# V projection of the attention pairs: once feature-major, then transposed into the even and odd tiles

## The edit

V is projected like Q and K, in blocks of 512 tokens, into a new bf16 buffer `VT` (features by tokens), with evictions alternating between ScalarE and VectorE. TensorE then transposes `VT` in groups of up to four tiles of 128 tokens into banks 6 and 7, once from offset 0 for `Ve` and, for latent tokens, once from offset 64 for `Vo`; two copies per group put the two heads into place. Every transpose names all of `VT` as its input, so it waits for the last block written.

```diff
--- before.py
+++ after.py
@@ -706,18 +706,32 @@
             proj_fm(bk, bkey, w, wk, 384, b * BS, BS)
             act(gs[:, sl], bk[:, 0:BS], AF.Silu, [bkey], ["gs"])
 
-        def vproj(dst, dkey, i, t0):
+        VT = LA.bf16(T)
+        for b in range(NBk):
+            sl = slice(b * BS, (b + 1) * BS)
             bk, bkey = nb("proj", [0, 1])
-            for k in range(8):
-                mm(bk[:, 0:128], hT[:, k, t0:t0 + 128], w[:, k, 256:384], k == 0, k == 7, [wk, "hT"], [bkey])
-            eng_ = "act" if bkey[1] == 0 else "dve"
-            cp(dst[:, i, 0, 0:64], bk[:, 0:64], [bkey], [(dkey, i, 0)], eng=eng_)
-            cp(dst[:, i, 1, 64:128], bk[:, 64:128], [bkey], [(dkey, i, 1)], eng=eng_)
-        for i in range(NT):
-            vproj(Ve, "Ve", i, i * 128)
+            proj_fm(bk, bkey, w, wk, 256, b * BS, BS)
+            if bkey[1] == 0:
+                act(VT[:, sl], bk[:, 0:BS], AF.Identity, [bkey], ["VT"])
+            else:
+                cp(VT[:, sl], bk[:, 0:BS], [bkey], ["VT"])
+
+        def vtrans(dst, dname, ntile, off):
+            for g0 in range(0, ntile, 4):
+                ng = min(4, ntile - g0)
+                bt, btkey = nb("tp", [6, 7])
+                btb = bt.bitcast(BF16)
+                for j in range(ng):
+                    t0 = off + (g0 + j) * 128
+                    tr(btb[:, j * 128:(j + 1) * 128], VT[:, t0:t0 + 128], ident_b, ["VT", "cbf"], [btkey])
+                src3 = btb[:, 0:ng * 128].rearrange("p (j m) -> p j m", m=128)
+                eng_ = "act" if btkey[1] == 6 else "dve"
+                cp(dst[:, g0:g0 + ng, 0, 0:64], src3[:, :, 0:64], [btkey], [(dname, g0 + j, 0) for j in range(ng)], eng=eng_)
+                cp(dst[:, g0:g0 + ng, 1, 64:128], src3[:, :, 64:128], [btkey], [(dname, g0 + j, 1) for j in range(ng)], eng=eng_)
+
+        vtrans(Ve, "Ve", NT, 0)
         if sample:
-            for i in range(NT - 1):
-                vproj(Vo, "Vo", i, 64 + i * 128)
+            vtrans(Vo, "Vo", NT - 1, 64)
         if sample:
             bt, btkey = nb("tp", [6])
             btb = bt.bitcast(BF16)
```

## The program it belongs to

```python
parts = jnp.split(h @ w_in, np.cumsum(EVEN_SPLITS)[:-1].tolist(), axis=-1)
q_a, z_f, z_b, v_a, g_a, q_b, k_b, v_b, g_b = parts
...
qh, kh, vh = (split_heads(t, H_B) for t in (q_b, k_b, v_b))
if ctx_kv is None:
    o_b = context_attention(qh, kh, vh)                  # prompts
else:
    o_b = neighbourhood_attention(qh, kh, vh, ctx_kv[0], ctx_kv[1], rel_bias)   # latent tokens
```

## Where the time went without the edit

| | |
|---|---|
| median of 2 runs | 2994.42 us (2984.07 to 3004.78) |
| the profiled execution's own time | 2997.03 us |
| its span (slowest of 8 cores) | 2995.5 us |
| TensorE busy | 1626.1 us, 54% |
| ScalarE busy | 1384.8 us, 46% |
| VectorE busy | 1228.0 us, 41% |
| GpSimd busy | 357.0 us, 12% |
| share of the chain that ended last | PE 34%, ACT 21%, DVE 18%, DMA 14%, issue 10% |

### Its profile

One profiled execution on the slowest core, in us unless ns is written; L12 is line 12 of the kernel. 1 busy time (PEld: TensorE's weight loads), 2 busy tenths in 40 slices (PEclk: granted clock), 3 DMA queues, 4 the chain that ended last, 5 costly groups with the idle time before them and its releaser, 6 DMA issues.

```text
span 2995.5 us, 36443 instructions; the slowest of 8 cores (2953.8 to 2995.5 us)
## 1 busy us (share of the span) xinstructions
PE 1626.1 (54%) x9360; PEld 782.3 (26%) x9360; DVE 1228.0 (41%) x2471; ACT 1384.8 (46%) x3180; POOL 357.0 (12%) x252
## 2 busy tenths in 40 slices
PE   2245657666669888884653454442453554444422
PEld 1132324233235455452321111110111222111100
DVE  2245536363552342443435555454332433113751
ACT  0166658575664453552345544444113654323740
POOL 1000000000001101100003333322001000100320
PEclk9566575656656656565766666665775565566556
DMA  7850010101001202003330000101334222345334
GB/s 125 149 99 1 7 15 2 20 2 17 1 9 22 29 2 29 15 2 113 140 64 7 7 7 7 11 4 49 119 113 77 26 26 28 29 92 116 32 82 52
DMA packets 172521, 130.65 MB, mean 44 GB/s; under 512 B 135456, under 2 KB 152992, under 8 KB 172064
## 3 DMA queue, kind: packets, MB, share of 16 engines
q0 software_dynamic: 135296, 44.57, 14.1%
q1 hardware_dynamic: 37024, 83.75, 9.0%
HBM read 146.64 MB, written 26.23 MB: 58 GB/s over the span
## 4 chain that ended last, share of the span: by engine, by line
PE 34%; ACT 21%; DVE 18%; DMA 14%; issue 10%; POOL 1%; DVEq 1%; ACTq 0%; SPq 0%; POOLq 0%
PE bank L247 33%; ACT phase L260 11%; DVE phase L263 6%; ACT phase L276 5%; ACT L260 5%; DVE phase L272 4%; DMA persist<-w_in_e 3%; DMA phase<-w_mod 2%; DVE phase L287 2%; DMA persist<-xall 2%; DMA persist<-xres 2%; DVE persist L263 1%; DMA phase<-w_out_e 1%; DMA phase<-w_out_o 1%; DVE phase L269 1%
## 5 line engine op out<-in xcount | busy, mean ns | idle before, releaser
L247 PE MATMUL bank<-persist 128*128 128x128 bf16 (+1 forms) x3744 | 757.5, 372 | 322.1 <-ACT phase L260 156.2
L247 PE MATMUL bank<-phase 64*128 64x64 bf16 (+7 forms) x4448 | 599.0, 261 | 459.2 <-ACT phase L276 185.0
L247 PEld LDWEIGHTS bank<-persist 128*128 128x128 bf16 x3744 | 353.0, 115 | 720.3 <-issue 667.9
L247 PEld LDWEIGHTS bank<-phase 128*128 128x128 bf16 (+2 forms) x4448 | 310.3, 113 | 747.1 <-issue 636.5
L263 DVE TENSOR_TENSOR phase<-phase 128x1024 f32<-128x1024 f32 (+4 forms) x180 | 227.0, 1261 | 411.2 <-ACT phase L260 331.2
L247 PE MATMUL bank<-phase,persist 128*128 128x512 bf16 (+1 forms) x680 | 225.4, 497 | 313.2 <-DVE phase L263 147.2
L276 ACT ACTIVATE phase<-phase 128x128 bf16<-128x128 f32 (+3 forms) x704 | 210.9, 354 | 290.5 <-DVE phase L272 242.1
L276 ACT ACTIVATE phase<-bank 128x128 f32<-128x128 f32 (+3 forms) x988 | 217.4, 286 | 216.4 <-PE bank L247 157.8
L260 ACT ACTIVATE phase<-phase 128x256 bf16<-128x256 f32 (+6 forms) x464 | 243.3, 540 | 147.5 <-DVE phase L263 77.9
L260 ACT ACTIVATE phase<-persist 128x1024 f32<-128x1024 f32 x60 | 63.5, 1058 | 518.2 <-DVE persist L263 382.9
L260 ACT ACT_TABLE_LOAD x168 | 215.5, 1283 | 154.8 <-PE bank L247 123.6
(11 more groups left out here) (41 smaller groups left out, 863.5 us busy)
## 6 DMA issues: line engine op xcount, KB each, us to landing
persist<-xall SPq DMA_DIRECT2D x20, 1024.0 KB, 6.9
persist<-w_in_e POOLq DMA_DIRECT2D x72, 256.0 KB, 4.4
phase<-w_mod POOLq DMA_DIRECT2D x12, 1024.0 KB, 17.8
xres<-persist SPq DMA_DIRECT2D x10, 1024.0 KB, 4.9
persist<-xres SPq DMA_DIRECT2D x10, 1024.0 KB, 7.0
y_all<-persist SPq DMA_DIRECT2D x10, 1024.0 KB, 4.9
persist<-w_in_o POOLq DMA_DIRECT2D x32, 256.0 KB, 4.5
phase<-w_out_e SPq DMA_DIRECT2D x16, 512.0 KB, 4.8
```

The lines of the kernel that those rows point to most:

```text
L247: P.op("pe", lambda e: e.matmul(out, lhsT=lhsT, rhs=rhs, start=start, stop=stop, **kw), r, w)
```

## Measured

New time over old: 0.9904, so faster.

The changed kernel takes 2954.25 us (median of 18 runs) where the kernel before, measured beside it, takes 2980.43 us (median of 17). The ratio is 0.9904, with a 95% interval of 0.9874 to 0.9933: about 29 us less. Nine of the 18 runs took 2939 to 2948 us and nine 2961 to 2986 us, the longer ones with a lower granted clock on the cores of one die, so the median lies in the gap between the two.

The account below looks back on a forecast made before the run. The prediction took TensorE to bound the latent V stretch and GpSimd's fill to be on the path in the first three prompt pairs. 2994.4 - 21 (latent) - 11 (prompt) = 2962 us, range 2940 to 2985 us.

Parts of the forecast that it names:

- the old stage: Latent pairs, V tiles as pairs of 16 short matmuls until the context-key transposes: 20.1 us in all, evictions hidden.
- the new stage: Latent pairs after the change: four blocks, one exposed eviction, then eight groups of transposes with copies, 14.8 us in sum.
- What bound the latent V stage: Stretch around the V projection in the four latent pairs: claimed bound by TensorE, with evictions hidden.
- the open eviction: Latent pairs, after the four blocks: one exposed eviction, estimated 0.8 us, because transposes wait for the last part of VT.
- Four blocks: Latent V projection after the change: four blocks of wide matmuls at 2.1 us each, 8.4 us.
- the eight groups of transposes and copies: Latent pairs, after the eviction: groups of four transposes with two copies each, 1.4 us for every two groups, 5.6 us.
- The gain of a latent pair: Latent V stage falls from 20.1 to 14.8 us: 5.3 us saved a pair, 21 us in four.
- The prompt pairs: First three prompt pairs, path through GpSimd's fill of Ve: about 5 us less if VectorE copies, 2.5 if ScalarE; 11 us.
- The fourth pair, forecast to stay: Last prompt pair: without the wait for GpSimd's fill, so no gain claimed.
- The way to a slower kernel: New latent V stretch: PE's clock drops, blocks take twice 2.1 us, kernel about 3006 us; slower by over 2% given 0.02.

## Review

### Why the prediction was right in its total and wrong in its reason

**The time.** Forecast were 32 us less; measured were about 29 us (ratio 0.9904, 0.9874 to 0.9933). The median of before came out 14 us lower when it was taken again, 2980.43 for 2994.42 us, so the measured 2954.25 us lies 8 us under the forecast of 2962 us though the gain was a little smaller.

A wrong reason did not spoil the number because the sum did not use it: the old stage entered with its length as read from the trace, 20.1 us (20.2 by its own rows), and only the new stage was added up from parts. For that difference it does not matter what bound the old stage. In part the total was lucky: the latent gain was 13.8 us on the slowest core and 25.2 us on a core at the full clock, and the forecast of 21 us, four times the first pair of one core, lies between them.

**What bound the latent V stage: wrong.** The prediction said that TensorE's work bound it, with the copies hidden. The main cause of the gain is another: the old stage ran 31 small tiles of V through two PSUM banks (the buffers that matmuls write to), and each tile waited until the copies had emptied its bank. A turn for two tiles was 0.62 us for 8 matmuls, 0.37 us for two copies and about 0.23 us between them, 1.22 us; the 16 matmuls of a turn take 0.90 us when nothing holds them. With the old V path and nothing altered but four banks in place of two, the kernel took 0.9922 of before (0.9894 to 0.9949), and the latent pairs shrank by 19.8 us on a core at the full clock. The new path in the latent pairs alone took 0.9924 and gave 25.2 us there. So four fifths of the latent gain are to be had without the projection in another form. One copy a tile instead of two, with two banks, took 5.0 us off the four pairs: the loop follows the copies.

The step that failed was to read a chain of TensorE pieces with 0.08 us of "issue" between them as work. On the slowest core, at a granted clock of 0.81, the profile counts 1.21 us of a 1.29 us turn as matmuls, and the reading rested on that core alone; at the full clock the turn was 1.22 us, hardly shorter, while a wide matmul went from 0.264 to 0.218 us. The 16 matmuls, dense, are an estimated 1.09 us at 0.81 (0.90 us times 0.264 over 0.218), so the loop held there too, though by less. No run with four banks was granted 0.81 in this stage, so that part stays an estimate. A stage that gains 5% when TensorE's matmuls gain 17% is not bound by TensorE.

**What projecting once is worth: less than it looks.** With V projected twice in the new form the kernel was back at 0.9991 of before (0.9967 to 1.0015), 28 us above the change on the full-clock latent pairs. So the new path needs the halved work: it saves about 7 us a pair against 31 densely fed tiles, and pays about 6 us back for the open eviction and the transposes. The gain of a full-clock pair is then 5.0 us for the end of the wait on two banks (19.8 us over four) plus 7.0 us for half the projection (28.2 us over four) less 5.7 us, the rest of the sum, for eviction and transposes: 6.3 us. Four banks, with V projected as before, are nearly as good. The Trainium skill, in "Perfetto Trace Analysis", section "Matmul Optimizations", asks that all PSUM banks be leveraged; the run with four banks agrees, with its 19.8 us.

**The terms of the new stage: right.** Four blocks at 8.4 us measured 8.5 us on the slowest core, the open eviction at 0.8 us measured 0.93 us with its hand-overs, the eight groups of transposes and copies at 5.6 us measured 5.6 us. The gain of a latent pair was forecast at 5.3 us; it measured 4.8 us on average at the granted clock of 0.81 and 6.3 us at 1.00 (25.2 over four), since there the blocks take 7.0 us while the old loop is nearly as long as ever. Forecast for four pairs were 21 us, between the 13.8 us of the slowest core, whose fourth pair ran at a higher clock before and gained nothing, and the 25.2 us of the core at 1.00.

**The prompt pairs: right, the total with some luck.** The forecast was that the path runs through GpSimd's fill, which waits behind the loads of the next weights, and that less is left behind it: 5 us less a pair where VectorE copies, 2.5 us where ScalarE does, 11 us in all (about the mean of the two, three times; with VectorE copying in one of the three, as it did, these prices give 10 us). From the fill's end to the first product with V the slowest core took 5.9, 5.2 and 5.9 us before and 3.2, 0.7 and 3.2 us after: 2.7, 4.5 and 2.7 us, with VectorE copying in the second. The fourth pair, forecast to stay, gave another 1.6 us there and 0.9 us on core 0; with it all four came to 10.7 us on either core. The new path in the prompt pairs alone gave 0.9957 (0.9943 to 0.9972). With the fill put ahead of the loads, the two pairs that kept the old path fell from 33.9 and 33.4 us to 25.7 and 24.4 us, and what the new path still gained over two pairs fell from 7.1 to 3.2 us or less: the fill was the bound. Four banks in the latent pairs together with this order, and V projected as before everywhere, were not run.

**The way to a slower kernel**, a low TensorE clock through the new blocks, did not come: their granted clock was 0.81 on the slowest core, as before, and 1.00 on core 0. The price put on it, twice the time of a block, was also too high from 0.81: where the granted clock was 0.50, the lower level, at the start of the first prompt pair, a wide matmul started every 0.43 us, 1.6 times 0.264 us.

### What to carry to other kernels

Where small matmul groups go through two PSUM banks, add up one bank's loop (matmuls, hand-over, copies, hand-over) before calling the stage bound by TensorE, and look at a core with another granted clock: a stage that hardly follows the clock is not bound by TensorE. More banks are then the first thing to try; here they gave four fifths of what a new form of the projection gave in the latent pairs. And a fill or load in an engine's queue ahead of what the others wait for costs its place: putting a 1 us fill ahead of four loads took 8 to 9 us off a prompt pair with the same work. A kernel with that order, the old V path in the latent pairs and the new one in two of the four prompt pairs, ran 29 us faster than the kernel before (one run), as much as the new path everywhere.

### What the runs showed of the hardware that was not expected

- A short matmul with its own weight load ran every 56.5 ns in the dense stretch (240 in 13.57 us at a granted clock of 1.00), and a wide one every 0.218 us (96 in 20.89 us). The Trainium skill, "TensorE: Matmul & The Clock Gate", section "Back-to-back issue gap", gives about 81 ns and 131 ns for such streams of loads and matmuls; these runs do not bear that out, and the measurement decides.
- TensorE's busy share in the profile overstated its work: 15.74 of 18.00 us for 242 matmuls that take 13.7 us at 56.5 ns each.
- Core 0 and core 5, on different dies, ran the same dense stretches at different granted clocks, 1.00 and 0.81, in one execution (1.00 is the upper level, 2.4 GHz, 0.50 the lower, 1.2 GHz; 0.81 is what the records show between them), and the first latent pair of the kernel before took 114.4 us on one and 120.2 us on the other.
- The granted clock falls earlier after the change: on the slowest core it is 0.71 in the window of the transposes and 0.50 right behind it. The rows of scores ran at 0.50 before the change too, once it had fallen there, so little was lost by it: the V stage ended 5.1 us sooner after the barrier, and the pair as a whole was 4.8 us shorter. Windows of the kernel after, on the slowest core:

```profile
910.60:935.90 25.30, 25.30 (x96) 10.29 (x96) 2.77 (x4) 4.78 (x8) 11.94 (x9) 0.81 0.32 27
936.90:941.00 4.10, 2.35 (x25) 1.79 (x26) 1.38 (x6) 1.98 (x6) 0.00 (x0) 0.71 0.02 4
941.00:943.40 2.40, 1.28 (x10) 0.80 (x11) 0.98 (x6) 0.94 (x4) 0.00 (x0) 0.50 0.00 0
```
